# One stream of weights, issued from one queue or from two

**Profile.** How to read it: one execution, slowest core, us unless ns; L and a number is a source line. 1 busy time by engine, 2 the same in 40 slices (tenths; PEclk the granted TensorE clock), 3 DMA queues, 4 the chain that set the end, 5 groups by cost and what they waited for, 6 DMA issues and landing times.

```text
span 756.8 us, 9516 instructions; the slowest of 8 cores (741.5 to 756.8 us)
## 1 busy us (share of the span) xinstructions
PE 670.1 (89%) x3390; PEld 298.5 (39%) x3390; DVE 391.8 (52%) x1160; ACT 114.5 (15%) x220; POOL 227.6 (30%) x325
## 2 busy tenths in 40 slices
PE   0499999999999999999989999988998978978664
PEld 0267434434554444444433444423444423322111
DVE  1283475995453818376062775781786647720001
ACT  4522000001120031120001112110221021110010
POOL 0620000071043523740450273460483532014000
PEclk9999999988888888899997999999999998989998
DMA  8999999999899999999999899999999999999993
GB/s 254 323 325 325 313 332 323 329 329 309 242 321 289 312 307 338 313 329 328 323 334 316 255 320 330 323 335 325 336 324 330 329 277 330 339 323 336 321 336 138
DMA packets 75846, 236.92 MB, mean 313 GB/s; under 512 B 15534, under 2 KB 16406, under 8 KB 75030
## 3 DMA queue, kind: packets, MB, share of 16 engines
q1 hardware_dynamic: 64772, 229.44, 93.5%
q10 hardware_dynamic: 10004, 5.44, 3.0%
q0 software_dynamic: 1024, 1.44, 0.8%
HBM read 231.99 MB, written 0.52 MB: 307 GB/s over the span
## 4 chain that ended last, share of the span: by engine, by line
PE 56%; DMA 25%; DVE 10%; issue 5%; SPq 1%; ACTq 1%; ACT 0%; POOL 0%; DVEq 0%; POOLq 0%
DMA wslot<-stream 23%; PE acc L562 22%; PE up L503 9%; PE acc L447 4%; PE up L504 4%; PE states L593 3%; PE states L503 2%; PE states L608 2%; PE vturn L574 2%; PE acc L556 1%; DMA U<-uP 1%; DVE SE L1337 1%; PE up L469 1%; DMA yD<-uD 1%; PE states L469 1%
## 5 line engine op out<-in xcount | busy, mean ns | idle before, releaser
L562 PE MATMUL acc<-wslot,ho 128*64 128x512 f32 x768 | 193.2, 641 | 8.4 <-DMA wslot<-stream 8.4
L1337 DVE TENSOR_TENSOR SE<-states,E 128x352 f32<-128x352 f32 x64 | 30.6, 519 | 165.6 <-PE states L593 165.1
L503 PE MATMUL up<-h,uslot 128*128 128x512 f32 x192 | 106.3, 637 | 0.0
L562 PEld LDWEIGHTS acc<-wslot,ho 128*64 128x64 f32 x768 | 52.6, 143 | 116.0 <-issue 94.0
L447 PE MATMUL acc<-wslot,cs 128*2 128x512 f32 x384 | 59.3, 622 | 7.9 <-DMA wslot<-stream 7.9
L504 PE MATMUL up<-h,uslot 128*128 128x256 f32 x192 | 60.0, 396 | 0.0
L504 PEld LDWEIGHTS up<-h,uslot 128*128 128x128 f32 x192 | 38.3, 200 | 49.5 <-issue 49.5
L963 POOL TENSOR_TENSOR Bp<-Bq,A 128x256 f32<-128x256 f32 x32 | 20.4, 636 | 111.4 <-PE vturn L574 110.3
L593 PE MATMUL states<-U,VT 128*64 128x159 f32 x512 | 44.4, 318 | 6.6 <-DMA U<-uS 5.3
L562 PE MATMUL acc<-wslot,mT 128*64 128x512 f32 x128 | 34.5, 617 | 15.5 <-DMA wslot<-stream 15.4
L593 PEld LDWEIGHTS states<-U,VT 128*64 128x64 f32 x512 | 37.6, 146 | 24.8 <-issue 18.2
(11 more groups left out here) (299 smaller groups left out, 971.9 us busy)
## 6 DMA issues: line engine op xcount, KB each, us to landing
wslot<-stream SPq DMA_DIRECT2D x408, 512.0 KB, 15.3
uslot<-u_stream SPq DMA_DIRECT2D x32, 256.0 KB, 15.1
xn<-x SPq DMA_DIRECT2D x4, 1024.0 KB, 13.3
cn<-ctx SPq DMA_DIRECT2D x2, 1024.0 KB, 22.0
bcs<-ssm_bc ACTq DMA_DIRECT2D x8, 256.0 KB, 7.7
U<-uS ACTq DMA_DIRECT2D x32, 44.0 KB, 12.3
U<-uS POOLq DMA_DIRECT2D x32, 44.0 KB, 6.8
U<-uP ACTq DMA_DIRECT2D x16, 38.5 KB, 8.5
```

What stands on the lines that cost most here:

```text
L503: mm(main, w, h[:, k, 0:T], start=(k == 0), stop=(k == KD - 1))
L562: last = mm(acc[64 * hh:64 * hh + 64, bank, :], xs(k), w[:, hh * 512:hh * 512 + 512], **f)
L1337: tt(SE[:, part, :].rearrange("p (c n) -> p c n", c=EXT), far_, E8[:, c, part, :].unsqueeze(2).to_broadcast([128, PB, 2 * NG, L]), ALU.mult)
```

**Old kernel.**

| | before |
|---|---|
| median of 3 runs (lowest, highest) | 769.54 us (761.65, 776.1) |
| profiled execution, its own time | 758.5 us |
| its span on the slowest core (the others) | 756.8 us (741.5 to 751.5) |
| busy: PE, DVE, ACT, POOL | 89%, 52%, 15%, 30% |
| granted clock, median of die 0 and of die 1 | 0.979, 0.942 |
| DMA of the whole span | 236.92 MB, mean 313 GB/s |
| share of SyncE's queue (q1), of ACT's (q10) | 93.5%, 3.0% |
| chain that ended last: PE, DMA, DVE | 56%, 25%, 10% |

**Reference program.**

```python
mod_x = jax.nn.silu(c) @ w_ada[l] + b_ada[l]
h_x = _rmsnorm(x, g_pre[l]) * (1 + sc_x) + sh_x
parts_x = _split_proj(h_x @ w_in[l])          # xa, ba, ca, za, u, zb, f, zc, gl
...
ya = _conv_branch(xa, ba, ca, za, conv_w, on_grid) @ proj_a
y = jax.nn.gelu(y_ssm + ssm_d * u)            # y_ssm: two scans over the tokens, one per direction
y = (y @ glu_wa) * jax.nn.sigmoid(y @ glu_wb) * jax.nn.silu(zb)
yb = y @ proj_b
yc = ((_fourier_mix(f) @ fourier_w) * jax.nn.silu(zc)) @ proj_c
g = jax.nn.sigmoid(gl).reshape(gl.shape[:-1] + (N_BRANCH, D_MODEL))
m = g[..., 0, :] * ya + g[..., 1, :] * yb + g[..., 2, :] * yc
o = m @ w_out
return s + gate * _rmsnorm(o, g_post)
```

**Modification.** From unit `POS["gate0"] + 6` = 38 on, SyncE issues only the first half unit of each unit. The second is issued by ACT, on ACT's queue, at the step of `PLAN` at which TensorE works the unit six before it. The wait on `w_used` is the same function of v for both. The slots, the bytes and the order in which TensorE uses them are unchanged.

```diff
+TWO_QUEUES_FROM = POS["gate0"] + NS
...
+    def weights(queue, v):
+
+        if v >= 2 * NS:
+            queue.wait_ge(w_used, v - 2 * NS + 1)
+        queue.dma_start(wslot[:, v % (2 * NS), :], stream[v]).then_inc(w_in_s[v % (2 * NS)], 16)
+
...
     def _(sp):
         def unit(u):
 
-            for v in (2 * u, 2 * u + 1):
-                if v >= 2 * NS:
-                    sp.wait_ge(w_used, v - 2 * NS + 1)
-                sp.dma_start(wslot[:, v % (2 * NS), :], stream[v]).then_inc(w_in_s[v % (2 * NS)], 16)
+            weights(sp, 2 * u)
+            if u < TWO_QUEUES_FROM:
+                weights(sp, 2 * u + 1)
...
         for step in PLAN:
             kind = step[0]
-            if kind == "end":
+            if kind == "unit":
+                u = POS[step[1]] + step[2] + NS
+                if u < POS["wo1"] + 8:
+                    weights(act, 2 * u + 1)
+            elif kind == "end":
                 evacuate(step[1])
```

**Effect.** The kernel now needs 1.8% more time.

| | before | after |
|---|---|---|
| median of 6 runs each (lowest, highest) | 765.6 us (749.82, 776.1) | 769.69 us (767.61, 809.07) |
| ratio, with its 95% interval | | 1.0181 (1.0098 to 1.0264) |
| profiled execution, span of the slowest core | 756.8 us | 765.6 us |
| busy PE, ACT | 89%, 15% | 87%, 15% |
| bytes, mean rate | 236.92 MB, 313 GB/s | 236.92 MB, 309 GB/s |

The kernel became slower by 1.8%, with an interval from 1.0% to 2.6%. The ratio is taken over the fast runs alone, those in which neither die was held back, and so it differs from the ratio of the medians over all six runs, 1.005. The slowest profiled core had a granted clock of 0.937 before and of 0.940 after, and the mean over the 8 cores was 0.960 both times, so that the two profiles can be laid side by side.

A forecast was written before the change was run, and what follows sets the result against it. From unit 38 on the kernel was taken as bound by its weight stream more than by TensorE. 769.5 + 0 (rate) + 6 (late) + 3 (early waits) = 778.5 us; predicted 778 us, range 762 to 802 us.

The forecast's parts named there:

- `U<-uP` on the late chain: Small transfer on ACT's queue ahead of yD<-uD: expected to cost about its added latency, 6.8 us.
- the early waits: Two waits of ACT for U<-uS early in the main part: 3 us more each, of which 3 us taken.
- The rate, put at 0: DMA engines already nearly full, so a second queue brings no bytes forward: 0 us from the rate itself.
- The other side that the prediction named: Two queues keep the 16 engines fuller than one: about 756 us; faster by over 2% had chance 0.08.
- Small transfers land later: On ACT's queue behind half the weights: 15.3 us to land; U<-uP 6.8, U<-uS 3, yD<-uD 7.6 us more.
- The late chain: yD<-uD and one U<-uP ahead of it: 7.6 + 6.8 = 14.4 us added late, of which 6 us taken.
- The late term of 6 us: What was taken of 14.4 us added late, as weights in flight cover more than half.
- ACT holds weights while it waits: While ACT waits for U<-uP and U<-uS it issues no weights either; no separate size given.

The follow-up runs named there:

- the kernel with the quiet stretches: Against the change, ACT issues only 88 of 166 second half units, away from its small transfers and waits; SyncE issues the rest: 754.61 us against 752.53 us before.

**Why the prediction was right, and where its steps were off.**

**The main cause.** The second queue was not empty. ACT's queue and ACT's list carry small transfers that the rest of the kernel waits for, and the weights were put ahead of them and between them. With ACT issuing weights only in the stretches away from these transfers (88 of the 166 half units) the kernel took 754.61 us against 752.53 us for the kernel before, a ratio of 1.0017 (0.9972 to 1.0062); with all 166 it was 1.0181 (1.0098 to 1.0264).

**The time.** The prediction said 778 us from 769.5 us, 1.1% slower, by 9 us. The ratio measured is 1.018, its interval reaches down to 1.010, and at equal granted clock a second measurement of the change found 9.1 us (+-0.7). The median itself, 769.69 us, lies inside the range of 762 to 802 us; it lies below the forecast because the kernel before also had a lower median, 765.6 us, when it was run again. That the size came out so close is partly luck: two of the terms behind it, the transfer `U<-uP` on the late chain and the early waits, did not come about in the way that was given, as told below.

**The rate, put at 0: right.** In stretches of 5 us in which the 16 engines were at least 95% busy, the cores moved 323 to 326 GB/s before and 322 to 329 GB/s after. What grew was the time they ran partly empty. Counted as the bytes missing in the other stretches between 150 us and the end, it was 2.6 to 9.5 us before and 8.2 to 19.2 us after, by core. It grew in two places above all: between 150 and 215 us, from 1.2 to 5.5 us in the mean of the cores, and between 600 and 680 us, from 0.3 to 4.6 us. In most of that time no slot was free, so it was TensorE that had been delayed, not the loads. The Trainium skill says the same of the rate in "DMA: Bandwidth & Descriptors", section "Issuing engines are not separate DMA queues": transfers of all issuers run on the same 16 engines, and a second issuer saves only the time of issuing. The rates of these traces agree. The other side that the prediction named, two queues that keep the engines fuller and bring the time to 756 us, did not come: the mean rate fell from 313 to 309 GB/s.

**Small transfers land later: right in kind, wrong in size.** The prediction gave them the time of a weight, 15.3 us: 6.8 us more for `U<-uP`, 7.6 us for `yD<-uD`, 3 us for `U<-uS`. In the median they took 3.4 us more, 5.3 us more, and on the slowest core 1.0 us less.

**The early waits: the wrong transfer.** The prediction said that the small transfers on ACT's queue would take longer, and so two waits of ACT for `U<-uS` would grow by 3 us each. One of them, for block 0 of the eight blocks of `U`, grew from 6.93 to 15.34 us. But what it waited for was not on ACT's queue: ACT's own transfers of that block landed no later than before. The late ones were GpSimd's, because GpSimd had first to wait for a chunk of scan weights, `bcs`, which the prediction had no term for. ACT came to issue that chunk at 150.1 to 153.3 us in place of 141.8 to 143.6 us, since its list now waits for TensorE ahead of each issue of weights, and behind the weights the chunk took 13.2 to 14.0 us in place of 7.3 to 8.2 us. That delayed a copy out of PSUM, and TensorE's wait for it went from nothing to a mean of 3.6 us. In a kernel with all weights on SyncE's queue and `bcs` issued as late as here, it landed in 7.1 to 8.0 us, GpSimd's transfers went out on time on six cores, and TensorE had no such wait there; so the late issue alone is not enough. The second wait, in block 2, was for ACT's own transfers; it grew by 7 to 10 us on six of the 8 cores, but not on the other two, the slowest among them, nor when the change was measured again.

**The late chain: one term right, one not there.** The prediction counted 7.6 us for `yD<-uD` and 6.8 us for a `U<-uP` ahead of it, and took 6 us of the two. `yD<-uD` on the chain grew from 7.36 to 13.24 us, and TensorE's wait for VectorE behind it from 1.3 to 7.2 us, by the same 5.9 us. But that `U<-uP` became shorter, 6.56 us in place of 9.75 us. And some 10 us ahead of this wait TensorE had another one, for `U<-uS`, of 5.0 to 7.0 us; it is gone on six cores after, and 1.1 and 2.4 us on the other two. Together the two waits come to 8.0 us before and 8.0 us after, in the mean of the cores. The late term of 6 us, read as waits of TensorE at that place, is therefore not borne out, although the engines ran emptier there. What did grow, by 7.2 us in the mean (32.2 to 39.4 us from 150 us on), were TensorE's waits for weights, which fits the time that the engines carrying them had lost.

**Where the loss is made.** The prediction took 3 us for the early blocks and 6 us for the late one. At equal clock, starting two queues at unit 52, behind the first two blocks, brought the loss from 9.1 to 6.1 us, and starting at unit 76, behind the third, to 4.4 us. So the early part is about 3 us, with a standard error of 1.5 us; whether the third block has a part is not shown (1.7 us, +-1.3); and 4.4 us (+-0.8) are left for five blocks and `yD<-uD`, against the 6 us of the prediction.

**ACT holds weights while it waits: seen, but small.** A second half unit was up to 18.1 us late. But giving the 24 most held half units back to SyncE gained nothing (10.0 us against 9.1 us). In the trace of the change the engines that carry the weights had idle time with a slot free and its load not issued for only 2.3 us of 19 us in the mean of the cores, against 0.2 us before: the transfers in flight and the landed weights cover the rest of such a gap. A kernel with one queue, in which SyncE waits for ACT at the same steps, lost 3.6 us (+-0.5); it holds the loads behind as well, and also issues `bcs` late, so this is no clean price of the hold.

**What stays open.** How the loss behind block 0 divides between longer landing, ACT's later issues and held weights. Moving the small transfers to GpSimd's queue didn't decide it: `bcs` stayed behind the weights, the moved transfers were issued late, and the kernel was no better (12.7 us, or 6.7 us by its cores with a clock over 0.93). No kernel was run in which `bcs` alone was taken from behind the weights.

**What to carry to other kernels.**

Before bulk loads are moved to another engine's queue, list everything that this queue and this engine's list carry already, and who waits for it, over several engines if need be: here ACT waited for GpSimd, which waited for a transfer of ACT. The price is paid in the one transfer that is waited for and not in the median. Here it came in two ways that added up: the small transfer took longer behind the bulk, and it was issued later, because each bulk issue ahead of it in the list waits for its slot. With the data engines as full as here, the second queue brought nothing, and it cost next to nothing only in the stretches where its issuer had no small transfer under way and no wait in its list.

**What the runs showed of the hardware.**

- The two queues did not keep one common order. In the kernel with the quiet stretches a half unit took 10.1 us on ACT's lighter queue and 15.7 us on SyncE's. In the change, on average 0.31 to 0.47 later half units had landed before a given one, by core, and none with the one queue of the kernel before. The Trainium skill, "DMA: Bandwidth & Descriptors", section "Queues, rings and completion order", says that each engine takes packets from the queues with work in turn; that fits a lighter queue that lands sooner.
- A core's span goes with its granted clock, and by more than the change cost. By the curve of the session with the later starting units, a core of the kernel before takes 735.8 us at a clock of 0.98 and 765.4 us at 0.88. The mean clock of that kernel was 0.891 on the chip where the change was measured again and 0.952 on the next. On the first of these the runs of the two kernels lay between 762.53 and 794.74 us before and between 763.96 and 795.7 us after: a difference of 9 us doesn't show in ranges that wide.
